# Expert stage: the next pair's gather moved ahead of the turning of the inner rows, which goes to PSUM banks 0 and 1

## What was changed

On PE the gather of the next pair, with its wait for `chosen`, goes from behind the down products to between the up products and the turning. The turned rows go to banks 0 and 1 in place of 6 and 7, and the two copies read them there. On DVE, `take_gathered` goes from behind L1383 to ahead of the copy L1381. Nothing is added or removed, and the queues of ACT and SP keep their order.

```diff
                             products(v)
+                        if not last:
+                            e.wait_ge(s["hi_ready"], i + 1)
+                            gather(i + 1)
                         e.wait_ge(s["stage_d"], i + 1)
                         for k in range(KD):
-                            ins = e.transpose(PS[:, 6 + k // 4, (k % 4) * P:(k % 4 + 1) * P], hid[:, k * P:(k + 1) * P], ident)
+                            ins = e.transpose(PS[:, k // 4, (k % 4) * P:(k % 4 + 1) * P], hid[:, k * P:(k + 1) * P], ident)
...
                         for v in range(8, 12):
                             products(v)
-                        if not last:
-                            e.wait_ge(s["hi_ready"], i + 1)
-                            gather(i + 1)
                         e.wait_ge(s["lo_ready"], i + 1)
...
-                        e.activation(hid_T[:, 0:512], PS[:, 6, :], ACT.Copy).then_inc(s["stage_f"], 1)
+                        e.activation(hid_T[:, 0:512], PS[:, 0, :], ACT.Copy).then_inc(s["stage_f"], 1)
...
                         e.tensor_tensor(hid2, hid2, PS[:, 2:4, :], ALU.mult).then_inc(s["stage_d"], 1)
+                        if not last:
+                            take_gathered(i + 1)
                         e.wait_ge(s["stage_e"], i * 2 + 2)
-                        e.tensor_copy(hid_T[:, 512:1024], PS[:, 7, :]).then_inc(s["stage_g"], 1)
+                        e.tensor_copy(hid_T[:, 512:1024], PS[:, 1, :]).then_inc(s["stage_g"], 1)
                         e.wait_ge(s["output_taken"], i + 1)
                         e.scalar_tensor_tensor(result_lo[:, :, :], PS[:, 4:6, :], slot_weight, result_hi[:, :, :].bitcast(F32), ALU.mult, ALU.subtract).then_inc(s["lo_ready"], 1)
-                        if not last:
-                            take_gathered(i + 1)
```

## The program it belongs to

```python
def expert_choice_moe(h, w_router, w_gate_e, w_up_e, w_down_e):
    cap = EC_CAPACITY * s // N_EXPERTS          # 64
    affinity = softmax(h @ w_router)
    top_aff, idx = lax.top_k(jnp.swapaxes(affinity, 1, 2), cap)
    xe = h[bidx, idx]
    hid = silu(einsum('becd,edf->becf', xe, w_gate_e)) * einsum('becd,edf->becf', xe, w_up_e)
    ye = einsum('becf,efd->becd', hid, w_down_e)
    return zeros_like(h).at[bidx, idx].add(ye * top_aff[..., None])
```

## The kernel as it stood

| | |
|---|---|
| time, median of 3 runs | 3648.62 us (3647.8 to 3654.7) |
| profiled execution, own time | 3652.1 us |
| its span in the trace | 3650.0 us |
| PE busy | 3417.1 us, 94% of the span |
| DVE busy | 1758.2 us, 48% |
| ACT busy | 1071.5 us, 29% |

### Its profile

How to read it: one execution, slowest core, us unless ns; L and a number is a source line. 1 busy time by engine, 2 the same in 40 slices (tenths; PEclk the granted TensorE clock), 3 DMA queues, 4 the chain that set the end, 5 groups by cost and what they waited for, 6 DMA issues and landing times. The chain is left out here.

```text
span 3650.0 us, 42041 instructions
## 1 busy us (share of the span) xinstructions
PE 3417.1 (94%) x16412; PEld 2279.7 (62%) x16412; DVE 1758.2 (48%) x3027; ACT 1071.5 (29%) x1708; POOL 50.9 (1%) x46
## 2 busy tenths in 40 slices
PE   7999996999989999996999998999999999999999
PEld 5866673444446866675444445777766677777666
DVE  7766633212135875744121215568644355766444
ACT  4334322101024334331010104443433234433322
POOL 1000000000000200000000000000000000000000
PEclk9999998999999999998999999999999999999999
DMA  5531127999963441124999992212221331222213
GB/s 192 189 101 58 58 87 288 423 423 424 424 277 134 150 164 57 45 104 197 384 423 424 423 403 77 95 54 70 90 81 70 110 113 58 70 75 87 70 70 116
DMA packets 129424, 653.29 MB, mean 179 GB/s; under 512 B 22084, under 2 KB 32324, under 8 KB 62184
## 3 DMA queue, kind: packets, MB, share of 16 engines
q1 hardware_dynamic: 129256, 650.98, 46.2%
HBM read 632.54 MB, written 14.72 MB: 177 GB/s over the span
## 5 line engine op out<-in xcount | busy, mean ns | idle before, releaser
L1823 PE MATMUL ps<-normed_T_hi,ring_split 128*128 128x512 f32 (+1 forms) x1888 | 598.5, 398 | 0.0
L1823 PEld LDWEIGHTS ps<-normed_T_hi,ring_split 128*128 128x128 f32 (+1 forms) x1888 | 347.6, 187 | 98.4 <-issue 26.6
L1823 PE MATMUL ps<-normed_T_lo,ring_split 128*128 128x512 f32 (+1 forms) x944 | 369.5, 391 | 0.0
L2620 PE MATMUL ps<-normed_T_hi,ring_split 128*128 128x512 f32 x1024 | 336.4, 410 | 8.9 <-DVE branches L2886 7.6
L2184 DVE TENSOR_TENSOR ring_split<-weight_ring,ring_split 128x2048 fp32r<-128x2048 f32 x76 | 173.9, 2289 | 152.0 <-ACT ring_split L2033 151.7
L2620 PEld LDWEIGHTS ps<-normed_T_hi,ring_split 128*128 128x128 f32 x1024 | 193.1, 192 | 81.8 <-issue 32.7
L2620 PE MATMUL ps<-normed_T_lo,ring_split 128*128 128x512 f32 x512 | 202.8, 396 | 0.0
L1823 PEld LDWEIGHTS ps<-normed_T_lo,ring_split 128*128 128x128 f32 (+1 forms) x944 | 176.7, 187 | 39.2
L1879 PE MATMUL ps<-branches 128*128 128x512 f32 x384 | 173.0, 593 | 3.3 <-issue 2.9
L1308 PE MATMUL ps<-weight_ring,projected 128*64 128x512 f32 x768 | 167.9, 593 | 0.0
L2033 ACT ACTIVATE ring_split<-weight_ring 128x2048 fp32r<-128x2048 f32 x76 | 144.9, 1915 | 44.2 <-DMA weight_ring<-in_w_slabs 44.2
(11 more groups left out here) (454 smaller groups left out, 6076.9 us busy)
## 6 DMA issues: line engine op xcount, KB each, us to landing
weight_ring<-in_w_slabs SPq DMA_DIRECT2D x78, 1024.0 KB, 4.9
weight_ring<-in_w_exp_gate SPq DMA_DIRECT2D x48, 1024.0 KB, 16.8
weight_ring<-in_w_exp_down SPq DMA_DIRECT2D x48, 1024.0 KB, 12.1
weight_ring<-in_w_exp_up SPq DMA_DIRECT2D x48, 1024.0 KB, 20.4
weight_ring<-in_w_branch_gate SPq DMA_DIRECT2D x32, 1024.0 KB, 5.0
spare_weights<-in_w_exp_up SPq DMA_DIRECT2D x32, 1024.0 KB, 21.2
spare_weights<-in_w_exp_gate SPq DMA_DIRECT2D x32, 1024.0 KB, 20.2
spare_weights<-in_w_exp_down SPq DMA_DIRECT2D x32, 1024.0 KB, 15.7
```

The costliest lines, as they stand in the source:

```text
L1823: ins = e.matmul(dst, lhs(k, m), rhs(k, m), start=k == 0 and m == 0, stop=k == KD - 1 and m == 2)
L2620: ins = e.matmul(dst, lhs(k, m), rhs(k, m), start=k == 0 and m == 0, stop=k == KD - 1 and m == 2)
```

## Timing with the edit

About level: a run takes 0.46% more time than it did.

The changed kernel takes 3666.06 us (median of 5 runs, 3663.59 to 3671.57); its ratio to the kernel before is 1.0046, with a 95% interval from 1.0034 to 1.0058. It is slower by 17 us, where 18.2 were forecast. A second series gave a ratio of 1.0037 (1.0024 to 1.0051). The profiled execution has a span of 3669.4 us, 19.4 more than before. It was the slowest of its five runs, 5.5 us above their median; that of the kernel before was 3.5 above its median.

A forecast was written before the change was run, and what follows sets the result against it. PE, not the weights, was taken to bound the expert stages. Waits of +15.1 us and the clock's +3.1 us summed to +18.2 us, put on the median of 3648.62 as 3666.8 us, range 3655 to 3678.

The forecast's parts named there:

- What bounds the stage: In the two expert stages PE is the bound, not the weights, though the DMA engines run full.
- Wait A: PE's wait for DVE's L1379 ahead of the turning; forecast to go, -1.40 us in each of 14 pairs.
- Wait D: PE's wait for L1383 between down products and scatter, no longer hidden by the gather; +2.59 us in each of 14 pairs.
- The takings on DVE: Takings moved ahead of the copy of the turned rows: 0 forecast, 0.16 us to spare; scatter 0.11 us a pair shorter.
- wait B: PE's idle time of 0.99 us between turning and product 8, for the copy L1381; forecast to stay.
- Sum of the waits: -1.40 + 2.59 - 0.11 = +1.08 us a pair, times 14 = +15.1 us.
- The clock: Six falls of PE's granted clock behind the turning go, -9.3 us; 8 in 14 come at wait D, +12.4; net +3.1.
- the clock pays for all of it: Rival: falls at the turning vanish and wait D brings none; +5.8 us, 3654.4 us, inside 0.2%; chance 0.10.
- a fall at every wait: Rival: the clock falls at every wait D; +27.5 us, 3676.1 us; chance 0.10.
- a longer wait B: Rival: DVE's spare of 0.16 us doesn't hold, a full taking late adds 9.7 us; 3676.5 us; chance 0.07.
- late weights: Rival: up weights 4.6 us late in the last two pairs of each stage, +18 us on top; 3685 us; chance 0.02.

The follow-up runs named there:

- Half the traffic: The kernel before, with every expert load after the first eight places moving only half its columns; ratio to before 1.0004, output not the reference's.
- the result in halves: The changed kernel with the result made and scattered in two column halves, the first as soon as products 8 and 9 are done; 3635.7 us, ratio to before 0.9956.
- the banks alone: The kernel before with only the turned rows moved to banks 0 and 1, gather and takings left in place; 3649.41 us, ratio to before 0.9996.
- wait A filled: The kernel before with 9 unread transposes of xe ahead of the turning in each pair; 3642.59 us, ratio to before 0.9977.
- the gather in two: The changed kernel with gather blocks 0 to 3 ahead of the turning and 4 to 7 behind the down products, takings likewise; 3642.66 us, ratio to before 0.9972.
- wait D filled: The changed kernel with 18 unread transposes of xe behind the down products of each pair; 3655.6 us, ratio to before 1.0016.
- the repaired kernels: The changed kernel with the gather in two (3642.66 us), with the result in halves (3635.7 us), or with both edits together (3635.47 us).

## Looking back

### Why the prediction was right, point by point

**What bounds the stage: right.** PE bounded it before, though the DMA engines ran full. Half the traffic changed nothing.

**Wait A, -1.40 us a pair: right.** It is gone in 14 pairs and left in two.

**Wait D, +2.59 us a pair: right.** PE idles 2.52 to 2.53 us in each of 16 pairs. The last pair of the kernel before, the one pair with no gather, had shown it in full. Making the result in halves took it away by its cause.

**The takings on DVE, 0: right.** The spare was 0.18 us in each of the 14 pairs against 0.16 counted, and wait B stayed between 0.96 and 1.08 us. The scatter is shorter by the 0.11 us: 723.95 to 727.59 + 0.39 is 4.03 us.

**Sum of the waits, +1.08 us a pair: right.** The measured spacing is 58.56 - 57.47 = 1.09 us, so 15.3 us in 14 pairs.

**The clock, +3.1 us: wrong in its sign, small in its size.** The step said 8 falls behind 14 waits D. There were 4, in both profiles, at the 1.5 us forecast: the scatter took 5.53 us in the first pair (663.80 to 669.33) and 4.03 in the second. So the new place costs 6.0 us, not 12.4. The sum also left the last pairs as they were, but both had a fall behind A and B, where one had had it before: +1.5. With the 9.3 us of the six falls that went, the clock gave back 1.8 us in the stages by this count (14.0 - 15.3 = -1.3 by the windows), instead of costing 3.1. How often a wait brings a fall isn't a constant of the wait: behind 2.52 us in one piece it was 4 of 14 twice, 0 of 2 in the last pairs of before, 2 of 2 in those of the kernel with the banks alone and 1 of 2 with wait A filled; behind 1.33 and 0.99 us with a short turning between it was 7 of 16 in before, 6 of 16 with the banks alone, and 2 of 2 twice in the last pairs of the changed kernel. The step that failed is the reading that a longer idle time must bring more falls than the 6 of 14 before; what decides between fall and no fall in a pair stays open. The Trainium skill, in TensorE: Matmul & The Clock Gate, section "HAM oscillation", ties falls to longer idle gaps; the traces here show them behind shorter ones too, and none behind the turning once 9 transposes, 1.0 us of work, stood in wait A.

**What the sum left out.** The stages grew by 14.0 us, under the 18.2 forecast. The median came out nearer, at 17.4, and the two profiles have 5.4 and 6.3 us more outside the stages, where the forecast had nothing. In both, the windows behind the second stage have a lower clock than before, 0.98 against 0.99, and are 7.2 and 7.3 us longer. The other kernels of the table have 1448.0 to 1452.7 us there, before among them with 1451.2, and the gather in two 1454.7. The code behind the stages is the same in all. That these 7 us are an effect of the change is not shown: both profiled executions were the slowest of their series, 5.5 and 4.4 us above the median, and single runs of the unchanged kernel before differ by up to 13 us. Why the clock is lower there stays open; no run tested it. So the hit to within a microsecond is part luck: the stages missed by 4.2 us, and 3.4 us in the medians (5.4 in the profiles) came from outside them, with the opposite sign.

**The rivals.** That the clock pays for all of it would have needed at most one fall; there were four. Neither a fall at every wait nor a longer wait B nor late weights came about. Late weights did come, but in the repaired kernels, where PE got faster, not in the changed one.

### What to carry to other kernels

Moving independent work in front of a wait only helps if it did not already cover a longer wait where it stood: price the bare wait at the old place first, which a last round of the loop, the one without that work, often shows in the trace. Where one piece of work could cover two waits, cut it in two, or cut the producer of the longer wait so that the consumer can start on half. Here the first was shorter by pair (56.08 against 56.66 us), and the second also helped the last round, which has no such work to move. Then look for the next bound before counting the gain: here the weights took over after 10 to 15 us.

### What the runs showed of the hardware that was not expected

- Useless transposes in a wait made both kernels faster, by 7.7 and by 8.6 us in two stages, and the granted clock stayed up where it had fallen. Only PE's queue was changed.
- In both profiles of the changed kernel, untouched code behind the stages took 7 us more than before, with a lower granted clock there; with wait D filled it took 1449.0 us instead of 1458.4. Differences of 0.2% of this kernel can be made of that alone, and the window of the stage itself is the safer measure.
- Equal waits are followed by a fall of the clock in some pairs and not in others, within one execution. In the changed kernel it was 4 of 14 in both profiles: the first and fourth pair of the first stage in the one and the second and sixth in the other, and in the second stage the second and sixth in both.
